# First norm of a streaming encoder layer: squares added in pairs, the reciprocal ahead of three low parts, products of ones behind the spread

## What was changed

VectorE adds the squares of block 0 in four pairs, so that TensorE has 16 instead of 32 products of one column to make. VectorE's order becomes: four sums of pairs, one low part of weights, reciprocal, another low part, and the other two low parts inside the loop of the norm. ScalarE makes one high part of weights ahead of the root, one right behind it, and two between the high parts of x. Eight products of ones (128 columns each) stand between the spread and the first product tile. The order in which the weight halves of the first unit pair are split changes with it (`plain_split`).

```diff
 def plain_split(h, q, half):
-    return 4 * h + 2 * q + half
+
+    return 4 * h + (2 * q + half if h else 2 * half + q)
...
+        def x_add(dve, i):
+
+            dve.wait_ge(x_squared, 2 * i + 2)
+            tt(x_squares[0][:, 2 * i, :], x_squares[0][:, 2 * i, :], x_squares[0][:, 2 * i + 1, :], ALU.add).then_inc(x_summed, 1)
...
+        def keep_busy(n):
+
+            for _ in range(n):
+                nc.tensor.matmul(bank[2][:, 0:P], ones[:, :], ones[:, :], start=True, stop=True)
+
         def first_stat(pe):
-            for m in range(DT):
-                pe.wait_ge(x_squared, m + 1)
+            for i in range(KT):
+                pe.wait_ge(x_summed, i + 1)
                 for c in range(BW // P):
-                    mm = nc.tensor.matmul(STAT_BANK[0][:, c:c + 1], x_squares[0][:, m, c * P:(c + 1) * P], ones[:, 0:1],
-                                          start=(m == 0 and c == 0), stop=(m == DT - 1 and c == BW // P - 1))
-            mm.then_inc(stat_done, 1)
+                    mm = nc.tensor.matmul(STAT_BANK[0][:, c:c + 1], x_squares[0][:, 2 * i, c * P:(c + 1) * P], ones[:, 0:1],
+                                          start=(i == 0 and c == 0), stop=(i == KT - 1 and c == BW // P - 1))
+                if i == KT - 1:
+                    mm.then_inc(stat_done, 1)
...
-        def dve_norm_block(dve, b):
+        def dve_norm_block(dve, b, weights):
+
             dve.wait_ge(spread_done, b + 1)
             for m in range(DT + 1):
                 if m < DT:
                     x_norm(dve, b, m)
                 if m:
                     x_lo(dve, b, m - 1)
+                if m in weights:
+                    plain_lo(dve, 0, *weights[m])
...
             for m in range(DT):
                 x_square(act, 0, m)
+            plain_hi(act, 0, 0, 0)
             root(act, 0)
-            for q in range(2):
-                for half in range(2):
-                    plain_hi(act, 0, q, half)
+            plain_hi(act, 0, 1, 0)
             for m in range(DT):
                 x_hi(act, 0, m)
+                if m in (1, 2):
+                    plain_hi(act, 0, m - 1, 1)
...
-            for q in range(2):
-                for half in range(2):
-                    plain_lo(dve, 0, q, half)
+            for i in range(KT):
+                x_add(dve, i)
+            plain_lo(dve, 0, 0, 0)
+            recip(dve, 0)
+            plain_lo(dve, 0, 1, 0)
             dve.wait_ge(vec_loaded, 16)
-            recip(dve, 0)
-            dve_norm_block(dve, 0)
+            dve_norm_block(dve, 0, {2: (0, 1), 3: (1, 1)})
...
             pe.wait_ge(const_ready, 1)
-            for _ in range(WARM_UP):
-                nc.tensor.matmul(bank[2][:, 0:P], ones[:, :], ones[:, :], start=True, stop=True)
+            keep_busy(WARM_UP)
             pe.wait_ge(const_ready, 4)
             first_stat(pe)
             spread(pe, 0)
+            keep_busy(8)
             pe_plain_tile(pe, 0, True, {})
```

More of the change, by code:

```diff
@@ L537, in x_sum @@
                 if i:
-                    dve.wait_ge(x_summed, i)
+                    dve.wait_ge(x_summed, KT + i)
                 tt(x_squares[1][:, 0:n, :], x_squares[1][:, 0:n, :], x_squares[1][:, n:2 * n, :], ALU.add).then_inc(x_summed, 1)
+        def keep_busy(n):
+            for _ in range(n):
+                nc.tensor.matmul(bank[2][:, 0:P], ones[:, :], ones[:, :], start=True, stop=True)
         def first_stat(pe):
-            for m in range(DT):
-                pe.wait_ge(x_squared, m + 1)
+            for i in range(KT):
+                pe.wait_ge(x_summed, i + 1)
                 for c in range(BW // P):
-                    mm = nc.tensor.matmul(STAT_BANK[0][:, c:c + 1], x_squares[0][:, m, c * P:(c + 1) * P], ones[:, 0:1],
-                                          start=(m == 0 and c == 0), stop=(m == DT - 1 and c == BW // P - 1))
-            mm.then_inc(stat_done, 1)
+                    mm = nc.tensor.matmul(STAT_BANK[0][:, c:c + 1], x_squares[0][:, 2 * i, c * P:(c + 1) * P], ones[:, 0:1],
+                                          start=(i == 0 and c == 0), stop=(i == KT - 1 and c == BW // P - 1))
+                if i == KT - 1:
+                    mm.then_inc(stat_done, 1)
         def stat(pe, J):
             if J == 1:
-                pe.wait_ge(x_summed, 3)
+                pe.wait_ge(x_summed, KT + 3)
                 src = x_squares[1][:, 0, :]
@@ L2072, in _ @@
             recip(dve, 1)
-            dve_norm_block(dve, 1)
+            dve_norm_block(dve, 1, {})
             dve_plain(dve, 1)
```

## What the kernel has to compute

```python
def rms_norm(x, g):
    xf = x.astype(jnp.float32)
    y = xf * lax.rsqrt(jnp.mean(xf * xf, axis=-1, keepdims=True) + EPS)
    return (y * g.astype(jnp.float32)).astype(x.dtype)

def swiglu(h, w_in, w_out):
    a, b = jnp.split(h @ w_in, 2, axis=-1)
    return (jax.nn.silu(a) * b) @ w_out

h = x + 0.5 * rms_norm(swiglu(rms_norm(x, p["ffn1_pre_g"]), p["ffn1_w_in"], p["ffn1_w_out"]), p["ffn1_post_g"])
```

## Baseline

| what | value |
|---|---|
| time, median of 3 | 991.83 us |
| profiled execution, its own time | 989.29 us |
| its span on the slowest core (core 2) | 987.4 us |
| spans of the eight cores | 977.6 to 987.4 us |
| TensorE busy | 953.5 us (97%) |
| VectorE busy | 623.0 us (63%) |
| ScalarE busy | 363.5 us (37%) |
| mean granted TensorE clock, core 2 | 0.975 |
| waits of TensorE between 20 and 110 us | 3.5, 2.6 and 2.3 us |

### Profiler output for the unedited kernel

One profiled execution on the slowest core, in us unless ns is written; L12 is line 12 of the kernel. 1 busy time (PEld: TensorE's weight loads), 2 busy tenths in 40 slices (PEclk: granted clock), 3 DMA queues, 4 the chain that ended last, 5 costly groups with the idle time before them and its releaser, 6 DMA issues.

```text
span 987.4 us, 14122 instructions; the slowest of 8 cores (977.6 to 987.4 us)
## 1 busy us (share of the span) xinstructions
PE 953.5 (97%) x5240; PEld 827.4 (84%) x5240; DVE 623.0 (63%) x1179; ACT 363.5 (37%) x680; POOL 62.7 (6%) x185
## 2 busy tenths in 40 slices
PE   7999999999999999999899999999998979899997
PEld 7887788888888888887788888887888979899997
DVE  1795878787787878874488766688745933322202
ACT  3662333333333343333255546576352112300101
POOL 0000008700000000000000000000008000000000
PEclk7999999999999999999999999999999979999999
DMA  8211442234354635648998576663099869588870
GB/s 262 87 37 66 129 137 97 86 139 118 113 139 111 182 118 135 172 121 165 303 296 236 165 229 191 167 198 96 19 310 306 286 156 315 190 265 284 290 250 23
DMA packets 81812, 172.53 MB, mean 175 GB/s; under 512 B 13008, under 2 KB 26832, under 8 KB 81232
## 3 DMA queue, kind: packets, MB, share of 16 engines
q1 hardware_dynamic: 76944, 169.25, 56.9%
q10 hardware_dynamic: 4800, 2.38, 0.8%
HBM read 141.61 MB, written 32.08 MB: 176 GB/s over the span
## 4 chain that ended last, share of the span: by engine, by line
PE 87%; DMA 7%; DVE 3%; SPq 1%; ACT 1%; issue 1%; ACTq 0%; POOL 0%; DVEq 0%; POOLq 0%
PE bank L511 22%; PE bank L512 21%; PE bank L513 21%; PE bank L1750 8%; PE bank L1776 4%; PE bank L1351 2%; DMA big_own_sb<-tables_dram 2%; DMA u_dram<-x_reg_sb 2%; PE bank L1660 2%; DMA raw_reg_sb<-w_out 2%; PE bank L1691 2%; PE bank L545 1%; PE bank L2211 1%; DMA y_dram<-tb_sb 1%; DVE ring_parts_sb L405 1%
## 5 line engine op out<-in xcount | busy, mean ns | idle before, releaser
L511 PE MATMUL bank<-big_parts_sb,ring_parts_sb 128*128 128x512 f32 x692 | 273.1, 395 | 5.6 <-ACT bank L812 2.6
L512 PE MATMUL bank<-big_parts_sb,ring_parts_sb 128*128 128x512 f32 x692 | 271.5, 392 | 0.0
L513 PE MATMUL bank<-big_parts_sb,ring_parts_sb 128*128 128x512 f32 x692 | 271.4, 392 | 0.0
L405 DVE TENSOR_TENSOR ring_parts_sb<-raw_reg_sb,ring_parts_sb 128x512 fp32r<-128x512 f32 x255 | 172.9, 693 | 130.8 <-ACT ring_parts_sb L400 130.4
L400 ACT ACTIVATE ring_parts_sb<-raw_reg_sb 128x512 fp32r<-128x512 f32 x255 | 155.6, 625 | 135.5 <-PE bank L513 96.0
L511 PEld LDWEIGHTS bank<-big_parts_sb,ring_parts_sb 128*128 128x128 f32 x692 | 131.0, 189 | 34.6 <-issue 3.4
L513 PEld LDWEIGHTS bank<-big_parts_sb,ring_parts_sb 128*128 128x128 f32 x692 | 131.1, 190 | 27.4
L512 PEld LDWEIGHTS bank<-big_parts_sb,ring_parts_sb 128*128 128x128 f32 x692 | 131.1, 189 | 26.7
L511 PE MATMUL bank<-ring_parts_sb 128*128 128x512 f32 x308 | 120.4, 391 | 2.6 <-DVE ring_parts_sb L405 2.6
L513 PE MATMUL bank<-ring_parts_sb 128*128 128x512 f32 x308 | 120.0, 390 | 0.0
L512 PE MATMUL bank<-ring_parts_sb 128*128 128x512 f32 x308 | 120.0, 389 | 0.0
(11 more groups left out here) (271 smaller groups left out, 988.1 us busy)
## 6 DMA issues: line engine op xcount, KB each, us to landing
big_own_sb<-w_own SPq DMA_DIRECT2D x100, 512.0 KB, 5.6
raw_reg_sb<-w_gv SPq DMA_DIRECT2D x44, 512.0 KB, 4.5
raw_reg_sb<-hid_dram SPq DMA_DIRECT2D x77, 256.0 KB, 4.5
raw_reg_sb<-w_out SPq DMA_DIRECT2D x55, 256.0 KB, 3.7
tables_dram<-x_reg_sb SPq DMA_DIRECT2D x12, 512.0 KB, 7.3
hid_dram<-ta_sb SPq DMA_DIRECT2D x22, 256.0 KB, 5.4
hid_dram<-gates_reg_sb SPq DMA_DIRECT2D x22, 256.0 KB, 4.9
hid_dram<-ring_own_sb SPq DMA_DIRECT2D x22, 256.0 KB, 5.7
```

Of the source, the lines that this page charges most:

```text
L405: tt(w_lo[i], src, w_hi[i].bitcast(F32), ALU.subtract).then_inc(w_ready, 1)
L511: nc.tensor.matmul(out, ll, rh_, start=first, stop=False, skip_group_check=again)
L512: nc.tensor.matmul(out, lh, rh_, start=False, stop=False, skip_group_check=again)
L513: return nc.tensor.matmul(out, lh, rl, start=False, stop=last, skip_group_check=again)
```

## Expected

TensorE, busy 97% of the span, never recovers its start loss. Spread's end 3.9 us earlier, clock 1.75 back, less about 0.4 delay and a possible norm-loop wait: 4 to 5.2, taken as 4.6, giving 987.2 us, range 985.5 to 990.0.

## Timing with the edit

New time over old: 0.9932, so faster.

The changed kernel took 988.12 us, the median of 7 executions, against 993.71 us for the kernel before, measured alongside it (7 executions). The ratio is 0.9932, with a 95% interval of 0.9914 to 0.995: 0.68% faster, or 6.8 us of 993.71 (5 to 8.5). The prediction was 987.2 us. The ratio compares means, 987.03 us with 993.71 us, and leaves out the executions in which a die ran at a lower clock than the other late in the program (two of the seven of the changed kernel); in the experiments these were so many that three runs have no ratio, so the runs are judged by their stretches at the start, which such a die did not touch except where this is said.

What follows compares the result with a forecast made beforehand.

Steps and rivals of the forecast that it cites:

- Low parts ahead of the reciprocal: VectorE at the start: the reciprocal no longer waits behind four low parts of weights; 2.8 of 3.9 us up to the spread's end.
- Sums of pairs: Start, behind the last squares: VectorE's last pair 0.7 us, then 8 TensorE instructions, say 1.65; sums end at 16.7 us.
- The clock: First product tile on TensorE: full speed from the first product would give back 1.75 us.
- The delay of 0.4 us: Between spread and first product: products of ones, 4.2 us at 1.2 GHz, make the first product about 0.4 us late.
- The norm loop: VectorE's norm loop: two low parts, 1.25 us; last normed tile only about 2.6 us earlier, TensorE may wait for it.
- I expect the rest to keep it: After the first product tile: the rest of the kernel keeps the tile's gain, taken as 4.6 us.
- The way to the other side: High part ahead of the root waits for weights: first product 2.5 us later than before, 994.3 us; no separate chance given.

## Looking back

### Why the prediction was right, and where terms were off

The prediction named the chain that holds TensorE at the start, and three ways in which the change shortens it: fewer one-column products behind the last square, the reciprocal ahead of the low parts of weights, and full clock from the first product. It said 987.2 us, 4.6 less than the 991.83 us of three executions of the kernel before. Measured were 988.12 us, at 0.9932 (0.9914 to 0.995) of the time before. That the time came so close is in part luck: over all seven executions the kernel before took 993.71 us, from which 4.6 us less would be 989.1, and the measured gain of 6.8 us (5 to 8.5) is above the 4.6. The prediction held a gain of less than 0.5% for the likelier case (0.54 against 0.42), and that was not what came: the gain is 0.68%, with 0.5% at the lower end of its interval.

**The main cause.** From the end of the last square of block 0 to the start of the 48th product, the last of the first product tile, the kernel before takes 25.42 us (mean of eight cores), the changed one 19.39, and 19.38 in a second run. That is 6.0 us on TensorE's path, and TensorE is busy for 97% of the span. The largest part is the order of VectorE and ScalarE: the reciprocal started 3.23 us after the root, now 0.30. It stood behind four low parts of weights, and these could begin only when ScalarE, behind the root, had made their high parts: on core 2 VectorE was idle until 18.65 us, where the root had ended at 18.10. With the order alone changed in the kernel before, the stretch took 22.12 us; with the order alone put back in the changed kernel it took 21.42 instead of 19.39. Single cores that kept a mean clock of at least 0.965 ended 4.1 us earlier with the whole change and 3.0 us earlier with the order alone (standard errors about 1.2).

**Low parts ahead of the reciprocal: right.** The prediction priced all up to the end of the spread at 3.9 us, of which 2.8 for this; it gave 2.9. With the reciprocal back behind all low parts it came 2.63 us after the root.

**Sums of pairs: right in kind, sized from one core.** The prediction allowed 2.4 us from the last square (14.26) to the end of the sums (16.7), and the root came at 2.71, so the new chain was sized well. The old one was taken from core 2, where the root came 3.6 us after the last square; over all cores it was 4.49 (3.1 to 5.8), with last squares that ended anywhere from 12.7 to 14.3 us. So the stretch gave 1.78 us instead of about 1.1. What makes TensorE's queue of sums longer on one core than on another was not tested. With the sums of all squares put back alone, cores 0 to 5 took 20.54 us instead of 19.41; this way of pricing gives 1.1, the comparison of the two profiles 1.8, and how much of that difference is chance in the loads is open.

**The clock: right in kind, and also sized from one core.** Expected were a first product 0.4 us late and 1.75 us back at full clock. Measured: 0.36 us late, and 48 products in 11.40 instead of 13.09 us. But this 1.69 is what is left after the cost of the norm loop: with the products of ones alone put into the kernel before, whose loop has no low parts of weights, the 48 products took 10.90 us, 2.2 less. The 1.75 came from core 2, where the low clock ended 3.6 us behind the first product; in the mean of the cores it ended 4.9 us behind it before, and 0.3 us ahead of it after. Without the products of ones, all else as changed, it ended 4.1 us behind, and the stretch took 1.0 us more. The delay of 0.4 us came out right by two errors that cancel. The products of ones were priced at 4.2 us for 1.2 GHz throughout, and took 3.62 us on the two cores where the clock stayed at 0.50 behind them (2.68 on the slowest core, where it rose while they ran). And the clock rose 4.45 us after the start of the spread (3.4 to 6.1), not 3.6. The Trainium skill, TensorE: Matmul & The Clock Gate, says in its Part 1 on the clock gate that the half rate is the default state and that activity releases it. The trace of the changed kernel agrees: on every core the spread and the products of ones had run without a gap before the clock rose.

**The norm loop: about right.** Two low parts, 1.25 us together, in VectorE's loop were expected to cut the lead at the end of the tile, since TensorE, now fast, would wait for it; the 4.6 chosen has some 0.65 us for that (3.9, 1.75 and the delay of 0.4 come to 5.25). With the two low parts taken out of the loop the 48 products took 10.94 instead of 11.40 us, 0.46 us; on the cores where the clock was up before the first product it was 10.77 against 11.48, 0.7 us. TensorE's list of waits shows 0.2 us of it on the slowest core.

So the gain at the start was 6.0 us and not 4.6 because of the two terms read from core 2: the chain up to the spread gave 4.7 us instead of 3.9, and the clock, less the delay, 1.8 instead of 1.35.

**"I expect the rest to keep it": half wrong.** Of the lead of 5.5 us at the 288th product 4.2 were left at the 601st. TensorE waits 2.6 us there, up to about 101 us before and up to about 96 us after; with the change all eight cores dropped to 0.50 behind it, before two of eight did, and such a core needs about 1.5 us more. In the second run six cores dropped, and 4.7 us were left. With the products of ones left out it was seven cores, with the order alone four, with the reciprocal put back three. Why more cores drop was not tested. This loss took back part of a gain that had been priced too low, which is luck as well.

**The way to the other side: it did not happen.** The prediction's rival was that ScalarE's high part ahead of the root would wait for its weights, landing 17.8 us after an issue at 3.2. That 17.8 us is the longest of eight loads, and belongs to the fourth, issued at 8.0; the first, issued at 3.16, had landed at 14.40 us on core 2 of the kernel before. After the change it landed at 13.6 to 15.0 us. The high part did wait for it on five of eight cores, up to 0.97 us, and ended at 15.67 us at the latest; the root started behind it on every core and waited at least 1.09 us more for TensorE.

**What stays open.** The timing says 6.8 us (5 to 8.5). The start explains 6.0, with 4.2 to 4.7 left at the 601st product; single cores that kept a mean clock of at least 0.965 ended 4.1 us earlier in other executions (standard error about 1.2). The three agree only within their errors. With the products of ones left out, or with all squares summed again, 5.0 and 4.9 of the 6.0 us at the start remain, yet these kernels were timed only 1.9 and 1.7 us faster than the kernel before (intervals to 4.5 and 4.7 us). The clock's later course on each core moves single cores by several us: in the one profile the lead had shrunk to 2.3 us at the 3000th product, in the second run it was 4.1. How much of the 6.8 us is the change, and how much the clock's course, is therefore not shown.

### What to carry to other kernels

When a busy engine waits for a short chain, look at what stands in front of each link on its own engine: here a reciprocal of 0.18 us stood behind four operations whose results were wanted much later, and reordering it gave 2.9 us at that link without removing work. Price a chain that starts with a load, and a stretch of low clock, from all cores, not from one: both terms read from one core were too small here. Gains of this kind are seen in the stretch itself, whose mean over the cores came again within 0.01 us in a second run, while the total scatters by more than they are worth. Removing each part alone (2.0, 1.1 and 1.0 us) summed to 4.2 of 6.0 us, and two parts added alone gave 3.3 and 1.9, so parts are not to be added up. And a wait that a view shows as 0.2 us can cost more: look at the distance between the starts.

### What was not expected of the hardware

The clock fell to 0.50 while TensorE had no pause: in the kernel before, core 2 had TensorE busy for 4.07 of 4.10 us from 7.9 to 12.0 us at a granted 1.00, and for 5.80 of 6.00 us from 12.0 to 18.0 us at 0.52, all with products of one column. Being busy did not hold the clock here.

The eight products of ones did not always bring the clock up in time: in the changed kernel it rose about 0.9 us behind the first product on two of eight cores, and up to 1.1 us ahead of it on the others.

After the same wait of 2.6 us, the clock fell on two of eight cores in the kernel before, on eight and on six in two runs of the changed one, so that an idle time of fixed length had no fixed price: nothing on some cores, 1.5 us on most others, 2.9 on one.
